# First head's queries from tokens scaled by the norm's weights, root and shift put in behind the product

## What was changed

The first head's queries are products with `x * gain2`, without root and shift, and move into the block that takes the root. With them go 16 products of one column that multiply the shift by the same weights. In the next block VectorE multiplies the queries by the root and adds the multiplied shift. The tokens get their root in two halves, and ScalarE takes four of the shifts before it copies the first scores. The first head's keys (into a free part of `hT`) and the second head's weights are loaded in the block of the root, ahead of `x` and `mem`. Four products of `out_rest` go behind the first scores; the wait for iota goes behind `best_keys`.

```diff
         # the block that takes the root
                 def _(sp):
+                    sp.dma_start(first_head_keys[:, :, :], io["keys"][0:P, :].rearrange("p (s k) -> p s k", s=2)).then_inc(keys_in, 16)
+                    for side in range(2):
+                        load_weights(sp, 2 + side, 0, (wslot[:, 2 + side, :, :], weights(io["wq"], (2 + side) * P)))
                     sp.dma_start(xT[:, :, P:], ...).then_inc(x_rest_in, 16)
                     sp.dma_start(memT[:, :, :], ...).then_inc(mem_in, 16)
...
                     out_rest(pe, 0, [KC - 1])
+                    for side in range(2):
+                        weights_in(pe, side, 0)
+                        for k in range(KC):
+                            pe.matmul(ps[:, 7, side:side + 1], wslot[:, side, k, :], mod[:, 3 * KC + k, 0:1], start=k == 0, stop=k == KC - 1)
                     for half in range(2):
                         pe.wait_ge(out_squared, half + 1)
                         for n in range(4 * half, 4 * half + 4):
                             mm = pe.matmul(ps[:, 7, T - P:], ones[:, :], sq_first[:, n, :], start=n == 0, stop=n == KC - 1)
                     mm.then_inc(out_total, 1)
-                    out_rest(pe, 1, range(4))
+                    for k in range(KC):
+                        pe.wait_ge(n2_scaled, k + 1)
+                        for side in range(2):
+                            mm = pe.matmul(ps[:, 2 + side, 0:P], wslot[:, side, k, :], hT[:, k, 0:P], start=k == 0, stop=k == KC - 1)
+                            if k == KC - 1:
+                                mm.then_inc(mm_done[side], 1)
...
                         add_first(dve, n, True, xT[:, n, 0:P])
+                    dve.wait_ge(out_first_added, 2 * KC)
+                    for k in range(KC):
+                        dve.tensor_scalar(hT[:, k, 0:P], xT[:, k, 0:P], gain2[:, k:k + 1], None, ALU.mult).then_inc(n2_scaled, 1)
         # the next block: sync
-            load_keys(0, 0)
-            load_wq(sp, 1, 0, 1)
             sp.dma_start(iota16[:, :], io["const_iota16"]).then_inc(iota_in, 16)
         # tensor
+                if t == 0:
+                    pe.wait_ge(n2_out, KC)
                 for k in range(KC):
                     mm = pe.transpose(...)
...
-            first_query(0)
             first_score(0)
+            out_rest(pe, 1, range(4))
             turn_tokens(0)
             first_query(1)
         # scalar
-            for n in range(KC):
+            for n in range(4):
                 norm_out(n)
-            for h in range(2):
-                first_out(h)
-                first_left(h)
+            first_left(0)
+            for n in range(4, KC):
+                norm_out(n)
+            first_out(1)
+            first_left(1)
             exps(0, 0)
         # vector
                 best_keys(t, UNITS[t][u])
+                if (t, u) == (0, 0):
+                    dve.wait_ge(iota_in, 16)
                 best_pairs(len(UNITS[t][u]))
...
             dve.wait_ge(out_total, 3)
-            normed(slice(0, P))
-            dve.wait_ge(iota_in, 16)
+            for side in range(2):
+                projected(dve, side, 0)
+            first_rstd = rstd[:, 0:P].unsqueeze(1)
+            dve.tensor_copy(q_shift[:, :], ps[:, 7, 0:2])
+            link(dve.tensor_tensor(qT[:, :, 0:P], ps[:, 2:4, 0:P], first_rstd.broadcast_to([P, 2, P]), ALU.mult))
+            for side in range(2):
+                dve.tensor_scalar(qT[:, side, 0:P], qT[:, side, 0:P], q_shift[:, side:side + 1], None, ALU.add).then_inc(first_q_out, 1)
+            dve.wait_ge(n2_scaled, KC)
+            for half_ in range(2):
+                part = hT[:, 4 * half_:4 * half_ + 4, 0:P]
+                dve.tensor_tensor(part, part, first_rstd.broadcast_to([P, 4, P]), ALU.mult).then_inc(n2_scaled, 1)
             choose(0, 0)
```

More of the change, by code:

```diff
@@ L678, in over @@
             return nc.alloc_sbuf_tensor_at(name, shape, F32, offset=where[holder] + 4 * at)
+        n2_scaled, n2_out = sem("n2_scaled"), sem("n2_out")
         out_w = [over("fr_c_hi", f"wo_w{n}", n * D, [P, KC, P]) for n in range(4)] + [over("fr_x_lo", f"wo_w{n}", (n - 4) * D, [P, KC, P]) for n in range(4, KC)]
@@ L688, in first_sum @@
             return ps[:, n // 2, n % 2 * P:(n % 2 + 1) * P] if last else ps[:, n // 4, n % 4 * P:(n % 4 + 1) * P]
+        keys_in = sem("pe_keys_in")
+        first_head_keys = hT[:, KC - 2, P:P + 2 * NKEYS].rearrange("p (s k) -> p s k", s=2)
         def out_first(pe, n, chunks):
@@ L1279, in load_wq @@
             load_weights(sp, u, it, (wslot[:, u, :, :], weights(io["wq"], (2 * h + side) * P)))
-    n2_scaled, n2_out = sem("n2_scaled"), sem("n2_out")
     local = whole
@@ L1354, in program @@
     rstd2 = sb("la_rstd2", [P, HT], on=local)
+    q_shift = sb("pe_q_shift", [P, 2], on=local)
     carry = sb("la_carry", [P, CONV // P, 2], on=local)
@@ L1361, in program @@
     first_keys, first_q, first_q_out, first_scored, first_s, spot_clear = [sem(f"pe_{x}") for x in ("first_keys", "first_q", "first_q_out", "first_scored", "first_s", "spot_clear")]
-    keys_in, q_ready, scored, s_ready, h_turned, h_left, mem_left, tokens_in, iota_in = (sem("pe_keys_in"), sem("pe_q_ready"), sem("pe_scored"), sem("pe_s_ready"),
+    q_ready, scored, s_ready, h_turned, h_left, mem_left, tokens_in, iota_in = (sem("pe_q_ready"), sem("pe_scored"), sem("pe_s_ready"),
                                                                       sem("pe_h_turned"), sem("pe_h_left"), sem("pe_mem_left"), sem("pe_tokens_in"), sem("pe_iota_in"))
@@ L1781, in first_query @@
                 for k in range(KC):
-                    if h == 0:
-                        pe.wait_ge(n2_out, k + 1)
                     for side in range(2):
@@ L1797, in first_score @@
                     pe.wait_ge(first_q_out, 2 * h + side + 1)
-                    keys = keysT[:, h, side, :] if h < 2 else first_keysT[:, h - 2, side, :]
+                    keys = first_head_keys[:, side, :] if h == 0 else keysT[:, h, side, :] if h == 1 else first_keysT[:, h - 2, side, :]
                     mm = pe.matmul(first_s_of(h, side), qT[:, side, h % 2 * P:(h % 2 + 1) * P], keys, start=True, stop=True)
@@ L2315, in norm_out @@
             def norm_out(n):
-                act.wait_ge(n2_scaled, n + 1)
+                act.wait_ge(n2_scaled, KC + n // 4 + 1 if n < KC else n + 3)
                 cols, k = slice(P, T) if n >= KC else slice(0, P), n % KC
```

## The computation

```python
x = x + gt1 * (jnp.concatenate([na_x, hg_x], axis=-1) @ w_out[l])
h = rms_norm(x, norm2[l]) * (1 + sc2) + sh2        # modulate(rms_norm(x, norm2), sh2, sc2)
# peer_ffn(h), 8 heads p, 2 x 128 sub-keys, top 16 experts of 16384
q = (h @ wq).reshape(tokens, 8, 2, 128)
s = einsum('tpcd,pckd->tpck', q, sub_keys)
s1, i1 = top_k(s[:, :, 0], 16); s2, i2 = top_k(s[:, :, 1], 16)
cand = s1[..., :, None] + s2[..., None, :]          # idx, g: the 16 best sums, their softmax
a = gelu(einsum('tpkd,td->tpk', u[idx], h))
x = x + gt2 * einsum('tpk,tpkd->td', g * a, v[idx])
```

## Where the time went without the edit

| | us |
|---|---|
| median of 3 runs | 2934.86 |
| the runs | 2931.45, 2934.86, 2962.33 |
| profiled execution, own time | 2949.69 |
| span of its records | 2947.8 |
| TensorE / VectorE / GpSimd / ScalarE busy | 2335.8 / 1922.3 / 1073.3 / 959.3 |
| first and last start of a gather of `u` (L1762) | 468.8 / 1985.6 |
| mean granted TensorE clock | 0.889 |

### Its profile

How to read it: one execution, slowest core, us unless ns; L and a number is a source line. 1 busy time by engine, 2 the same in 40 slices (tenths; PEclk the granted TensorE clock), 3 DMA queues, 4 the chain that set the end, 5 groups by cost and what they waited for, 6 DMA issues and landing times.

```text
span 2947.8 us, 43923 instructions
## 1 busy us (share of the span) xinstructions
PE 2335.8 (79%) x16542; PEld 1728.3 (59%) x16542; DVE 1922.3 (65%) x4246; ACT 959.3 (33%) x1659; POOL 1073.3 (36%) x1029
## 2 busy tenths in 40 slices
PE   8999988864555555645567988856999999999998
PEld 5787876443200101111456877723777899996998
DVE  3667776886466665665897877753444576666665
ACT  4555652210100000000324333423433545455544
POOL 0000003354476766665756766574554000000000
PEclk8999999987777887767687999977999999999999
DMA  7422128688799999998999999997999345651564
GB/s 295 172 94 83 37 80 308 243 321 316 291 385 361 374 366 363 368 350 327 348 358 326 407 408 409 407 361 271 359 406 367 129 160 193 191 188 64 174 190 145
DMA packets 225235, 810.36 MB, mean 275 GB/s; under 512 B 24704, under 2 KB 30720, under 8 KB 223232
## 3 DMA queue, kind: packets, MB, share of 16 engines
q0 software_dynamic: 147456, 536.94, 47.7%
q1 hardware_dynamic: 77568, 270.61, 25.8%
HBM read 805.35 MB, written 2.10 MB: 274 GB/s over the span
## 4 chain that ended last, share of the span: by engine, by line
PE 38%; DVE 19%; issue 10%; another core or an unknown queue 7%; DMA 6%; POOL 3%; ACT 2%; SPq 0%; DVEq 0%; POOLq 0%; ACTq 0%
PE ps L1935 9%; PE ps L1936 8%; PE ps L1937 8%; DVE pe_ring L2766 6%; PE ps L1875 4%; DMA pe_ring<-in_v,pe_vidx 3%; PE ps L1830 3%; DVE la_w_lo L2814 2%; PE ps L2014 1%; POOL pe_ring L1762 1%; DVE pe_itop L2689 1%; POOL pe_ring L1768 1%; PE ps L2023 1%; PE ps L2235 1%
## 5 line engine op out<-in xcount | busy, mean ns | idle before, releaser
L1762 POOL DMA_INDIRECT pe_ring<-in_u,pe_idx x419 | 450.2, 1075 | 338.3 <-DVE pe_dots L2766 165.9
L1935 PE MATMUL ps<-la_h_hi,la_w_hi 128*128 128x256 f32 x1856 | 533.2, 287 | 33.8 <-DVE la_w_lo L2814 21.8
L1875 PE MATMUL ps<-pe_ring,pe_spot 128*32 128x512 f32 x1616 | 407.5, 739 | 188.0 <-DMA pe_ring<-in_v,pe_vidx 104.5
L1936 PE MATMUL ps<-la_h_lo,la_w_hi 128*128 128x256 f32 x1856 | 525.0, 283 | 0.0
L1937 PE MATMUL ps<-la_h_hi,la_w_lo 128*128 128x256 f32 x1856 | 524.9, 283 | 0.0
L2814 DVE TENSOR_TENSOR la_w_lo<-la_w_raw,la_w_hi 128x1024 fp32r<-128x1024 f32 (+1 forms) x368 | 440.3, 1197 | 90.7 <-ACT la_w_hi L2390 68.5
L1768 POOL DMA_INDIRECT pe_ring<-in_v,pe_vidx x404 | 419.1, 1037 | 207.2 <-issue 118.9
L2390 ACT ACTIVATE la_w_hi<-la_w_raw 128x1024 fp32r<-128x1024 f32 (+1 forms) x368 | 379.8, 1034 | 323.0 <-DMA la_w_raw<-in_down 88.1
L1935 PEld LDWEIGHTS ps<-la_h_hi,la_w_hi 128*128 128x128 f32 x1856 | 355.8, 192 | 70.9 <-issue 32.3
L1936 PEld LDWEIGHTS ps<-la_h_lo,la_w_hi 128*128 128x128 f32 x1856 | 353.4, 190 | 0.5
L1937 PEld LDWEIGHTS ps<-la_h_hi,la_w_lo 128*128 128x128 f32 x1856 | 353.2, 190 | 0.0
(11 more groups left out here) (402 smaller groups left out, 3855.5 us busy)
## 6 DMA issues: line engine op xcount, KB each, us to landing
la_w_raw<-in_gate SPq DMA_DIRECT2D x88, 512.0 KB
la_w_raw<-in_up SPq DMA_DIRECT2D x88, 512.0 KB
la_w_raw<-in_down SPq DMA_DIRECT2D x64, 448.0 KB
la_w_raw<-in_a_in SPq DMA_DIRECT2D x40, 512.0 KB
wring<-in_w_in SPq DMA_DIRECT2D x32, 512.0 KB
la_w_raw<-in_down SPq DMA_DIRECT2D x32, 512.0 KB
wring<-in_wq SPq DMA_DIRECT2D x22, 512.0 KB, 7.6
xT<-in_w_mod_rows SPq DMA_DIRECT2D x8, 1024.0 KB, 4.9
```

The source lines that it names most:

```text
L1762: pool.indirect_dma_start(row(n), None, io["u"], bass.IndirectOffsetOnAxis(idx[:, t, j:j + 1], 0)).then_inc(land[GATHERS[n][0]], 16)
L1875: return pe.matmul(ps[PER * grp:PER * grp + PER, half, :], spot[:, j // TOKENS % 2, grp, lo:lo + PER], row(n)[:, half * 512:(half + 1) * 5 ...
L1935: pe.matmul(slot(n), parts_hi[:, n % SPLIT, i, :], hi[:, k, :], start=first, stop=False)
L1936: pe.matmul(slot(n), parts_hi[:, n % SPLIT, i, :], lo[:, k, :], start=False, stop=False)
```

## Expected

The stretch before the first gather was taken to set the change, its delay passing whole through the gather stage: 2934.9 us plus 2 us of later selection gives 2937 us, range 2924 to 2957.

## Measured

About level: a run takes 0.31% more time than it did.

| | before | changed |
|---|---|---|
| median of 42 runs, us | 2947.03 | 2955.82 |
| lowest to highest | 2931.45 to 2966.95 | 2942.48 to 2975.91 |
| profiled execution, own time | 2949.69 | 2963.48 |
| span of its records | 2947.8 | 2961.6 |
| mean granted TensorE clock | 0.889 | 0.891 |

The ratio is 1.0031, 95% interval 1.0018 to 1.0045: 5 to 13 us slower, 9 by the middle. The medians of before differ from the table ahead of the prediction because 39 runs were added beside those of the changed kernel.

The account below looks back on a forecast made before the run.

Parts of the forecast that it names:

- The way to slower that was named as the strongest: Gather stage: another course of the gathers and a lower granted clock behind them, some 2970 us; chance of slower 0.05.
- weights, not columns, set the price of the one-column products: Block that takes the root: 16 one-column shift products pass the queries' 32 weight tiles, so they cost 3.65 us.
- where 4.6 were forecast: End of the block that takes the root: 3.65 + 3.65 - 2.75 = 4.6 us later, the next beginning near 456.3.
- where 2 were forecast: Before the first gather: selection starts near 460 in place of 458.04, 2 us later, and the kernel loses the same.
- The block behind it: Next block: VectorE's fix-up about 1.3 us, half the tokens about 0.7 more, four ScalarE shifts; selection starts near 460.
- the wait for iota, a small table that selection needs: Before selection: the wait ended the idle time at 458.04 but had little behind it, scores being there at 457.8.
- The fourth head's weights: TensorE awaits them for 11 us; they leave as the block that takes the root begins, later than before.
- That a shift of the first gather is the shift of the kernel: Gather stage, to about 1986 us: DMA engines 80 to 90% busy, so it neither hides nor enlarges a shifted start.

## Review

### Why the forecast of no change held, and the step that failed

The forecast was 2937 us, no change beyond 1%, as 2 us more than the 2934.9 of the first three runs; measured were 2955.82 us beside 2947.03 for the kernel before in 42 runs each, 0.31% more (0.18 to 0.45%). The level of the forecast was low because the first three runs of before were on the low side; what can be judged is the difference, 2 us against 5 to 13. For the same reason 2955.82 lies in the stated range, 2924 to 2957, by little more than 1 us. The way to slower that was named as the strongest, another course of the gathers with a lower granted clock and some 2970 us, is not what came: the mean granted clock is 0.891 beside 0.889.

**Main cause.** The traces show about half of the 9 us, and where it comes from. The kernel is slower because the block that takes the root became 7.55 us longer (15.19 in place of 7.64 us), of which the next block gave back 2.78, so that the first gather leaves 4.77 us later (29.60 in place of 24.83 us, counted from the start of the block of the root). Those 4.77 us are three terms, each measured by a kernel of its own. Without the 16 products of the shift the first gather left 1.35 us sooner than before the change. The products as 128 columns, at a full clock, put 2.87 us on that. The products as one column, as the change has them, put another 3.25 us on it, since behind their first 2.5 us the granted clock was 0.50 for 6.8 us: -1.35 + 2.87 + 3.25 = 4.77. The split of the first two is good to 0.4 us, by which VectorE's first operations took longer in the kernel without the products; the 3.25 is not touched by it.

**The step that failed** is that weights, not columns, set the price of the one-column products, 3.65 us at a full clock. The weights did set it at a full clock, as forecast: as 128 columns the 16 products, which pass 16 tiles of weights twice each (not 32 tiles), took 3.73 us, the block ended 4.29 us later than before where 4.6 were forecast, and the first gather left 1.52 us later where 2 were forecast. But one column is not without a price of its own. The granted clock fell from 1.00 to 0.50, from 2.4 to 1.2 GHz, behind the first 2.5 us of them: the products took 4.54 us, the sums of squares 3.76 in place of 1.95, the queries 4.39 in place of 3.74. The term was sized 3.65; the products of the shift, with what their clock cost the work behind them, measured 2.87 + 3.25 = 6.12 us at the first gather. A lower clock in this stretch stood nowhere in the forecast.

The Trainium skill says, in "TensorE: Matmul & The Clock Gate", section "What's actually happening", that the clock gate grants its share by how busy the engine has lately been. The two states that it lists there, 1.2 and 2.4 GHz, agree with this trace, 0.50 and 1.00 granted. But the profile's busy time did not foretell the fall, and here the measurement decides: PE shows 2.00 of 2.00 us busy in each window of 2 us from 446 to 458 us, while the clock fell at 449.5 and came back only at 456.4. The kernel whose clock held at 1.00 differs from that one only in the width of the shift's products, and in the six traces, of the two kernels and the four of the experiments, the clock fell in this stretch in the two with one-column products and in no other.

**The block behind it** came out as put: VectorE's fix-up, half of the tokens and four shifts on ScalarE were to let selection start 3.7 us into the block, and it started 3.62 us into it (463.29 - 459.67). That the wait for iota, a small table that selection needs, had little behind it held for the old order of loads, 0.2 us. It did not hold where the loads of the first head's keys and the second head's weights were made sooner and nothing else was changed: then iota ended the wait 0.9 us later.

**The fourth head's weights** were named as what TensorE awaits for 11 us. That was a misreading of a row of the chain of work that ended last, which names no releaser. The timeline of the kernel before shows the fourth head's products (L1785) done in that time, so their weights were there, and ScalarE waiting 11.19 us to copy the result:

```profile
471.26 3.73 PE L1785 MATMUL ps<-hT,pe_ring 128*128 128x128 f32 x32
...
481.80 0.45 ACT L2286 ACTIVATE pe_qT<-ps 128x128 f32<-128x128 f32 x2 [11.19 <-remote]
...
486.62 1.21 DVE L2766 CUSTOM_DVE_ANT_0 la_v<-la_v,ps 128x1024 f32<-128x1024 f32 x1
```

It did no harm to the sum. The first dot product starts 17.6 to 17.8 us after the first gather in the six traces (486.62 - 468.83 here), so nothing between the two adds to the delay.

**That a shift of the first gather is the shift of the kernel** held: with the products of the shift done six times over it was 38.9 us at the first gather and 39 us (30 to 49) in the time. The ground given, DMA engines 80 to 90% busy in the gather stage, was low: in the trace of the kernel before their share is 0.77 from 469 to 800 us and 0.93 to 1.01 from there to 1986.

**What stays open.** 4.77 us at the first gather is just below the interval of the whole, 5.3 to 13.3 us, and the kernel with 128-column products, 1.52 us late at its first gather, measured 2 to 14 us slower. Some 4 us may be lost later. No trace shows where. From the first gather of `v` to the last of `u` it is 1254.6 us before (1985.6 - 731.0) and 1262.9 changed, but over the six traces that stretch lies between 1248.0 and 1272.3, with the longest in the kernel without the products of the shift, which measured level with before. With those loads made sooner and nothing else changed the kernel took 1.0001 of before (0.998 to 1.002), which makes them an unlikely place. More runs of the kernels with and without the products of the shift would be needed; they were not made.

### What to carry to other kernels

Pulling a scale or a shift out of a product moves work, it doesn't remove it: count the shift's own products at the price of their weights (3.73 us for 16 of them at a full clock), and look for a place where TensorE is idle, which was not tried here. By its trace another order inside this block would gain little, which was not tried either: the block ended with the queries, at 459.38, while the root was there at 457.22. The products with one column kept TensorE busy in the profile and let its clock fall; if such products can't be avoided, look at the granted clock behind them, for the work that follows pays too, and try them wider: that was 3.25 us sooner at the first gather here, a gain too small to show in the time of the whole kernel. The stretch before the first of a long row of gathers passed its delay on whole (38.9 us came out as 39, 30 to 49), so such a stretch is worth reading to the tenth of a microsecond from the start of its own block, as the time of the whole kernel, with over 30 us from its fastest to its slowest run, does not resolve it.

### What the hardware showed that was not expected

- Wider products were faster: 32 passes over the same weights took 3.73 us with 128 columns each and 4.54 us with one, and the work behind them ran at a granted clock of 1.00 in place of 0.50. With 192 one-column passes in a row, from 445.3 us, the clock was 0.50 in every window of 2 us from 450 to 488, at full PE busy time, and was back at 1.00 from 490 us, behind 128-column products that began at 483.5.
- In all six traces, of the two kernels and the four of the experiments, ScalarE's copy of the fourth head's queries started 1.9 to 2.1 us after GpSimd had issued its ninth gather, long after the product that it waits for: 481.80 behind an issue that ended at 479.87 in the kernel before, with the product done at 474.99, and 487.18 behind 485.26 in the changed kernel. The profile names no releaser. What holds the signal back was not tested.

```profile
478.93 0.94 POOL L1762 DMA_INDIRECT pe_ring<-in_u,pe_idx  x1 [0.30 <-issue]
```

```profile
484.32 0.94 POOL L1778 DMA_INDIRECT pe_ring<-in_u,pe_idx  x1 [0.30 <-issue]
487.18 0.45 ACT L2302 ACTIVATE pe_qT<-ps 128x128 f32<-128x128 f32 x2 [9.12 <-remote]
```
